# Token rows of the next expert by an indirect DMA and transposes, in place of products with the selection

## The diff under test

When the second layer's input is normalized, GpSimd stores its 256 rows to a tensor in HBM (`rows_of_x`). For each next expert TensorE multiplies `sel` with the token numbers (`find_tokens`), VectorE copies the 128 numbers to `token_at` as integers (`read_tokens`), and GpSimd issues an indirect DMA which reads those rows into `xn[:, 0, :]`. TensorE transposes them (`turn_rows`), at the places where it did the gather before. Only the gather of expert 0 is left as products. The split of `xn`, which is done in place, waits for the stores. In the branch for few tokens VectorE makes `sel` one operation earlier, and the numbers go through bank 6; in the other branch they go through bank 2, and TensorE waits until they are read.

```diff
+        "token": (row + P * np.arange(2)[None, :]).astype(np.float32),
...
+        token_at = sb("token_at", [P, 1], I32)
+        rows_of_x = nc.dram_tensor("normed_rows", (T, D), F32).ap()
...
@@ GpSimd, after the inverse roots
+                else:
+                    for t in range(TT):
+                        pool.wait_ge(xn_done, TT * 3 + t + 1)
+                        pool.dma_start(rows_of_x[t * P:(t + 1) * P, :], xn[:, t, :]).then_inc(rows_stored, 16)
+                    pool.wait_ge(rows_stored, 16 * TT)
+                    for e in range(E):
+                        pool.wait_ge(gathered, 2 * e + 2)
+                        pool.wait_ge(index_ready, e + 1)
+                        pool.indirect_dma_start(out=xn[:, 0, :], out_offset=None, in_=rows_of_x[:, :],
+                                                in_offset=bass.IndirectOffsetOnAxis(ap=token_at[:, 0:1], axis=0)).then_inc(rows_loaded, 16)
...
@@ TensorE, unit
                     if name == "moe":
                         pe.wait_ge(sig_done, count(un, NCH, NCH))
-                        gather(e + 1, 0)
+                        turn_rows(e, 0)
...
                     project("gate", ch)
+                    if name == "moe" and ch == 1:
+                        pe.wait_ge(hid_done, count(un, NCH, 1))
+                        find_tokens(e, 2)
+                        pe.wait_ge(index_ready, e + 1)
                     project("up", ch)
...
+            def turn_rows(e, b0):
+
+                pe.wait_ge(rows_loaded, 16 * (e + 1))
+                for k in range(KD):
+                    last = pe.transpose(ps[:, b0 + k // 4, (k % 4) * P:(k % 4 + 1) * P], xn[:, 0, k * P:(k + 1) * P], ident)
+                    if k % 4 == 3:
+                        last.then_inc(gathered, 1)
+
+            def find_tokens(e, b):
+
+                pe.wait_ge(sel_ready, e + 2)
+                for t in range(TT):
+                    last = mm(ps[:, b, 0:1], sel[:, t, :].bitcast(F32), const("token")[:, t:t + 1], t == 0, t == TT - 1)
+                last.then_inc(index_found, 1)
...
@@ TensorE, few_tokens
                     products("up", ch)
+                    if ch == 0:
+                        pe.wait_ge(free[6], e + MOE_FIRST[6])
+                        find_tokens(e, 6)
...
                     if ch == GATHER_AT:
                         for b in (4, 5):
                             pe.wait_ge(free[b], e + MOE_FIRST[b])
-                        gather(e + 1, 4)
+                        turn_rows(e, 4)
...
@@ VectorE
+            def read_tokens(e, b):
+
+                dve.wait_ge(index_found, e + 1)
+                dve.tensor_copy(token_at[:, 0:1], ps[:, b, 0:1]).then_inc(index_ready, 1)
...
                         dve.wait_ge(xn_high, t + 1)
+                        dve.wait_ge(rows_stored, 16 * TT)
                         dve.tensor_tensor(xnl[:, t, :], xn[:, t, :], xnh[:, t, :].bitcast(F32), ALU.subtract).then_inc(xn_low, 1)
...
                         with dve.If(has_few(dve, e)):
+                            select(e + 1)
                             low_moe(5, e)
-                            select(e + 1)
+                            read_tokens(e, 6)
                             hidden(un, 0, few=True)
...
                             low_moe(7, e)
+                            read_tokens(e, 2)
                             low_moe(8, e)
```

More of the change, by code:

```diff
@@ L499, in build_trunk @@
         gathered = sem("tokens_gathered")
+        rows_stored = sem("normed_rows_stored")
+        rows_loaded = sem("token_rows_loaded")
+        index_found = sem("token_numbers_in_psum")
+        index_ready = sem("token_numbers_ready")
         xg_ready = sem("gathered_tokens_ready")
```

## What the kernel has to compute

```python
def moe_swiglu(h, w_router, w_gate, w_up, w_down):
    b, l, d = h.shape
    xf = h.reshape(b * l, d)                       # 256 x 1024
    logits = (xf @ w_router).astype(jnp.float32)
    top_val, top_idx = lax.top_k(logits, TOP_K)    # 2 of 8
    probs = jax.nn.softmax(top_val, axis=-1)
    combine = jnp.sum(jax.nn.one_hot(top_idx, N_EXPERTS, dtype=jnp.float32) * probs[..., None], axis=1)
    out = jnp.zeros_like(xf)
    for e in range(N_EXPERTS):                     # w_gate[e], w_up[e]: 1024 x 1408, w_down[e]: 1408 x 1024
        out = out + combine[:, e:e + 1].astype(xf.dtype) * swiglu(xf, w_gate[e], w_up[e], w_down[e])
    return out.reshape(b, l, d)
```

## Where the time went without the edit

| | |
|---|---|
| median of 3 runs | 1181.3 us (1181.03 to 1181.64) |
| the profiled execution: its time, its span | 1179.78 us, 1177.9 us |
| busy over the span: PE, DVE, ACT, POOL | 1091.0 (93%), 812.5 (69%), 657.2 (56%), 314.4 us (27%) |
| HBM read, written | 285.86 MB, 1.05 MB; 244 GB/s over the span |
| DMA queues' share of 16 engines: q1 (hardware), q0 (software) | 63.8%, 6.3% |

### Its profile

How to read it: one execution, slowest core, us unless ns; L and a number is a source line. 1 busy time by engine, 2 the same in 40 slices (tenths; PEclk the granted TensorE clock), 3 DMA queues, 4 the chain that set the end, 5 groups by cost and what they waited for, 6 DMA issues and landing times.

```text
span 1177.9 us, 17581 instructions
## 1 busy us (share of the span) xinstructions
PE 1091.0 (93%) x6742; PEld 967.8 (82%) x6743; DVE 812.5 (69%) x853; ACT 657.2 (56%) x706; POOL 314.4 (27%) x269
## 2 busy tenths in 40 slices
PE   2598999999999998999999699799999999999996
PEld 2488989879988996798998578799787878788885
DVE  5764886869777866336238577545588898979796
ACT  2435765553333435357664557434578777868773
POOL 1677587711000003985675100000000000000000
PEclk9999998999999998999999679899999999999998
DMA  9986586359887986454345248556589898989892
GB/s 339 355 268 223 189 282 248 108 178 349 289 313 265 334 291 214 156 182 141 114 155 179 72 170 290 196 158 204 202 309 352 291 356 294 346 305 333 317 318 89
DMA packets 138426, 287.81 MB, mean 244 GB/s; under 512 B 10084, under 2 KB 61436, under 8 KB 138108
## 3 DMA queue, kind: packets, MB, share of 16 engines
q1 hardware_dynamic: 128444, 260.43, 63.8%
q0 software_dynamic: 6832, 26.22, 6.3%
q10 hardware_dynamic: 3088, 0.28, 0.2%
HBM read 285.86 MB, written 1.05 MB: 244 GB/s over the span
## 4 chain that ended last, share of the span: by engine, by line
PE 78%; DVE 8%; POOL 5%; ACT 4%; issue 2%; DMA 2%; SPq 0%; DVEq 0%; ACTq 0%; POOLq 0%
PE ps L865 76%; POOL wl L643 4%; DVE acc L1756 3%; ACT wh L1436 1%; DMA ring<-in_w_in 1%; PE ps L1171 1%; DMA ring<-in_w_down_dense 1%; PE ps L923 1%; DVE big L1916 1%; DVE wl L643 1%; DMA bias<-in_b_ada 0%; DVE x L1932 0%; ACT xn L1627 0%; ACT big L1410 0%; POOL rstd L827 0%
## 5 line engine op out<-in xcount | busy, mean ns | idle before, releaser
L1436 ACT ACTIVATE wh<-ring 128x2048 fp32r<-128x2048 f32 (+2 forms) x144 | 262.0, 1826 | 175.9 <-DMA ring<-in_w_up_dense 34.2
L643 POOL TENSOR_TENSOR wl<-ring,wh 128x512 fp32r<-128x512 f32 (+2 forms) x192 | 258.5, 1383 | 137.4 <-ACT wh L1436 130.3
L865 PE MATMUL ps<-hTh,wl 128*128 128x256 f32 x976 | 273.8, 281 | 0.0
L643 DVE TENSOR_TENSOR wl<-ring,wh 128x2048 fp32r<-128x2048 f32 (+1 forms) x96 | 207.0, 2186 | 55.4 <-ACT wh L1436 55.4
L865 PE MATMUL ps<-hTh,wh 128*128 128x256 f32 x760 | 216.1, 284 | 1.8 <-DVE hTl L1736 1.7
L643 DVE TENSOR_TENSOR wl<-ring,whx 128x2048 fp32r<-128x2048 f32 (+2 forms) x90 | 183.1, 2050 | 45.4 <-ACT whx L1436 45.4
L865 PE MATMUL ps<-hTl,wh 128*128 128x256 f32 x760 | 213.6, 281 | 0.0
L1436 ACT ACTIVATE whx<-ring 128x2048 fp32r<-128x2048 f32 (+2 forms) x92 | 158.0, 1726 | 60.2 <-DMA ring<-in_w_gate_dense 27.4
L865 PEld LDWEIGHTS ps<-hTh,wl 128*128 128x128 f32 x976 | 187.1, 192 | 0.0
L825 POOL TENSOR_SCALAR var<-ss 128x1 f32<-128x1 f32 (+1 forms) x17 | 4.6, 269 | 554.0 <-ACT xn L1403 553.8
L865 PEld LDWEIGHTS ps<-hTh,wh 128*128 128x128 f32 x760 | 145.1, 191 | 5.1 <-issue 4.1
(11 more groups left out here) (262 smaller groups left out, 2059.4 us busy)
## 6 DMA issues: line engine op xcount, KB each, us to landing
ring<-in_w_down_moe SPq DMA_DIRECT2D x40, 1024.0 KB, 4.9
ring<-in_w_in SPq DMA_DIRECT2D x36, 1024.0 KB, 6.1
ring<-in_w_gate_moe SPq DMA_DIRECT2D x32, 1024.0 KB, 7.2
ring<-in_w_up_moe SPq DMA_DIRECT2D x32, 1024.0 KB, 6.4
ring<-in_w_ada SPq DMA_DIRECT2D x24, 1024.0 KB, 7.6
ring<-in_w_ada POOLq DMA_DIRECT2D x24, 1024.0 KB, 6.9
ring<-in_w_gate_moe SPq DMA_DIRECT2D x16, 768.0 KB, 4.5
ring<-in_w_up_moe SPq DMA_DIRECT2D x16, 768.0 KB, 4.5
```

The lines of the kernel that those rows point to most:

```text
L643: last = eng.tensor_tensor(low_of(key)[:, c], ring[:, slot(key), c], high_of(key)[:, c].bitcast(F32), ALU.subtract)
L865: return pe.matmul(o, a, b, start=start, stop=stop, **kw)
L1436: act.activation(high_of(key), ring[:, slot(key), 0:width(key)], ACT.Copy).then_inc(high, 1)
```

## A guess before measuring

The prediction took TensorE to bound the expert stage, with the DMA close behind. Its terms summed as 1181.3 - 17.5 (TensorE) + 2 (DMA) + 0.5 (stores) = 1166.3 us; it predicted 1166 us, range 1160 to 1178.

## Timing with the edit

The kernel now needs 0.82% more time.

The changed kernel is slower: 1190.5 us median (1189.7 to 1191.9, 4 runs) beside 1181.2 us (1179.7 to 1181.6, 4 runs) before, ratio 1.0082 (95% interval 1.0065 to 1.0100). The profiled execution took 1190.46 us, its span is 1188.7 us (before 1177.9).

A forecast was written before the change was run, and what follows sets the result against it.

The forecast's parts named there:

- The work taken off TensorE: Expert stage, TensorE: 32 products with the selection (3.52 us) removed per expert, 8 transposes (1.2 us at most) added.
- The sum: Total saving on TensorE over the eight experts, entered as 17.5 us from a working of 16 to 18 us.
- its saving of 2 us per expert: Expert stage: TensorE gives back about 2.0 us per expert after transposes and token-number products.
- a DMA near its limit: Five later experts: bursts near full DMA occupation cost 0.3 to 0.5 us each, 2 us in all.
- The term for the token numbers: Expert stage, TensorE: two one-column products that find the token numbers, estimated at 0.3 us from the product step.
- The row transfers: Each expert's row load: 16 us of products to land in, against a 7.3 us median for weights; DMA cost 2 us.
- The forecast's 17.4 and 0.5 MB: DMA per expert: rows of 0.5 MB added to 17.4 MB, given as 17.8 MB needing 50.8 us at full occupation.
- The stores: Before the routing: the split of xn waits for the stores of normalized rows, costing 0 to 2 us, taken as 0.5.
- The rival named in the prediction: Expert stage: rows land after the 16 us, 4 us late per expert, 32 us lost, 1196 us; chance of slower 0.13.

## Afterwards

### Why the prediction was wrong

It forecast 1166 us, 1.3% faster; measured were 1190.5 us, 0.8% slower. The main cause of the measured outcome is the way to the token numbers. With all buffers in their old places and the products merely replaced by transposes (of whatever stands in the row buffer), the kernel is faster, 0.9917 of before (1171 us). With the token numbers found and read as well, and the selection made earlier for them, still without row transfers, it is 1.0026 of before (1183 us): about 13 us lost, more than the transposes gain. The rest is smaller. With 1181 us as 1:

| step, in this order | ratio reached | effect |
|---|---|---|
| transposes in place of products, rows stored | 0.9917 (0.9888 to 0.9947) | -9.8 us |
| token numbers: products, copy, waits | 1.0026 (1.0000 to 1.0053) | +12.9 us |
| row transfers | 1.0055 (1.0032 to 1.0077) | +3.4 us |
| buffers from x on moved by 32 bytes | 1.0082 (1.0065 to 1.0100) | +3.2 us |

The last two have overlapping intervals and are sizes rather than proofs. The profiled executions give the same order. From the copy that starts the routing to TensorE's last instruction they took 496.4 us before, then 489.5, 502.6, 505.9 and 507.2 us down the table: -6.9, +13.1, +3.3 and +1.3 us. With the buffers moved by 64 bytes the token numbers cost 10.7 us (0.9976 to 1.0067) and the row transfers 5.9 us (1.0067 to 1.0117).

Point by point:

- **The work taken off TensorE was right.** The gather's 3.52 us became 0.79 us of transposes (forecast: at most 1.2). The sum took 17.5 us for the eight, near the better end of its working, which gives 16 to 18.
- **That it would all show was wrong.** The prediction took TensorE to bound the stage and its saving of 2 us per expert to come off, less 2 us in all for a DMA near its limit. With the transposes alone an expert with few tokens took 52.8 us in place of 53.7: 0.9 us saved of the 2.7 us. TensorE was 99% busy before, but that was no proof that it was alone at the limit. The gather had stood between the products of one chunk and the gate products of the next. Its 3.5 us had covered ScalarE, whose instructions run in order. These are ScalarE's lines in one later expert, before and with the transposes alone (all buffers in place); the experts start on TensorE at 1006.15 and 998.41:

```profile
1037.39 1.92 ACT L1436 ACTIVATE wh<-ring 128x2048 fp32r<-128x2048 f32 x1 [1.88 <-DMA ring<-in_w_down_moe]
1039.21 2.89 ACT L1452 ACTIVATE big<-ps,modc 128x128 f32<-128x128 f32 x8
1042.88 0.49 ACT L1488 ACTIVATE big<-ps 128x384 f32<-128x384 f32 x1 [0.78 <-PE ps L865]
```

```profile
1029.80 1.91 ACT L1467 ACTIVATE wh<-ring 128x2048 fp32r<-128x2048 f32 x1 [1.99 <-DMA ring<-in_w_down_moe]
1031.61 2.89 ACT L1483 ACTIVATE big<-ps,modc 128x128 f32<-128x128 f32 x8
1034.36 0.53 ACT L1519 ACTIVATE big<-ps 128x384 f32<-128x384 f32 x1
```

  The high part of a down weight comes first, behind that weight's load, then the scaling of the gathered tokens, then the Silu of the next hidden values. The high part stands at 31.2 and 31.4 us after the expert's start: it did not move, as the load did not come earlier. Before, the Silu then waited 0.78 us for TensorE's products; with the transposes alone TensorE is ahead, the Silu waits for nothing but its turn, and a down product waits for the hidden values:

```profile
985.14 0.47 PE L881 MATMUL ps<-wh,hidh 128*128 128x512 f32 x1 [0.94 <-DVE hidl L2045]
```

  This is read from the traces; no run took that order away.
- **The term for the token numbers was the step that failed.** It was priced as two one-column products, 0.3 us, from TensorE's step alone. The trace shows four instructions of 0.47 us in all, and before them a wait of about 1 us (0.97 us in the changed kernel, 1.13 us with the buffers in their old places), because VectorE makes the selection only after it has split the next weights and added the previous expert's sums; in the kernel before it was first needed by the gather, 14 us after it was made. In the changed kernel the product after the first of these lines would have started at 970.13:

```profile
969.90 0.39 PE L882 MATMUL ps<-whx,xgl 128*128 128x512 f32 x1
971.10 0.61 PE L882 MATMUL ps<-cst,sel 128*128 128x1 f32 x4 [0.81 <-DVE sel L2033]
971.57 0.48 PE L882 MATMUL ps<-whx,xgh 128*128 128x512 f32 x1
```

  The delay is not made up within the expert: the period went from 52.7 to 54.2 us. With the small products one block later no wait for the selection is left, and the time fell from 1.0026 to 0.9975 of before, about 6 us of the 13. The other half was not taken apart by a run. In the trace with the small products later TensorE still waits 2.5 us per later expert, in place of 1.8 with the transposes alone, and has the small products to do as well. Nor was the whole change, with its row transfers, run in that order, so whether it would beat the kernel before is open.
- **The row transfers: the size was nearly right, the mechanism partly.** Forecast was 2 us, measured about 3.4 us. (The forecast's 17.4 and 0.5 MB add up to 17.9 MB and 51.0 us of full occupation rather than 17.8 and 50.8, which changes nothing.) The rows took 12.3 us from issue to landing, not 7.3, but TensorE never waited for them. They cost by delaying weight loads, and unevenly: with buffers in place the later experts took 54.2, 54.2, 55.9 and 54.1 us with the row transfers and 54.2, 54.2, 54.1 and 54.5 us without. With buffers in place ScalarE waited 3.4 to 4.3 us in all per later expert for the last two loads of `up` weights when the rows were transferred, and 1.6 to 2.9 us when they were not. In a long expert of the changed kernel it waited 3.85 us for a load of `up` weights, where at the same place of the kernel before it waited 1.60 us:

```profile
988.38 1.49 ACT L1475 ACTIVATE wh<-ring 128x1536 fp32r<-128x1536 f32 x1 [3.85 <-DMA ring<-in_w_up_moe]
```

```profile
977.70 1.49 ACT L1436 ACTIVATE wh<-ring 128x1536 fp32r<-128x1536 f32 x1 [1.60 <-DMA ring<-in_w_up_moe]
```

  The Trainium skill (DMA: Bandwidth & Descriptors, "SWDGE vs HWDGE vs iDMA") says that transfers issued by GpSimd and by the hardware queues sit in different internal queues of the same DMA engines, which serve them in turn. The trace agrees as far as it goes: the indirect DMA of that expert began at 974.06 us, took GpSimd 7.26 us, and the weight load was late behind it.
- **The stores were priced at 0.5 us and cost nothing:** ahead of the routing VectorE had idled 4.87 us for TensorE, and now idles 1.29 us for the stores and still 1.15 us for TensorE. That the routing starts at 670.90 us in both profiles is luck: its input was done 2.36 us later in the changed kernel, and the router's products, at a higher granted clock (0.78 against 0.50), took 4.65 us in place of 6.99 us.
- **The places of the buffers were not in the prediction at all.** Two unused constant columns in the kernel before, which move x and all behind it by 32 bytes, made it 1.0113 of before (1.0074 to 1.0151) with the step of a 512-column product at 0.233 us in place of 0.229. In the changed kernel the same move is worth only about 3 us, perhaps because there the waits take up part of what the products lose, which was not tested. Moved by 64 bytes the change took 1.0117 of before.
- **The rival named in the prediction**, rows landing too late for the transposes, did not happen: it had the right sign and the wrong wait.

### What to carry to other kernels

An operation that is small in busy time is priced by what it waits for at the place where it is put: look up when the engine that feeds it (here VectorE's selection) is ready, and put it behind that moment. When work is taken off an engine that is 99% busy, check what the others do in that time, for it may be the time in which an in-order queue catches up with the loads; its freed time then turns into a wait. And a change that adds even a few bytes of constants ahead of the operands of TensorE is to be timed with the buffers left in their places, or the move is measured with it.

### What the runs showed of the hardware

- The step between pipelined fp32r products of 512 columns, at a granted clock of 1.00, depends on where the operands stand in SBUF: in the experts with few tokens 0.229 us in the original places, 0.233 us with x and the buffers behind it 32 bytes later, 0.228 us at 64 bytes later. For 256 columns the steps in the expert with many tokens were 0.113, 0.118 and 0.120 us. The place does not settle it alone. In the original places both the fast and the slow step occur, each over whole stretches: the kernel before took 0.113 us for 256 columns in that expert and 0.118 us between 260 and 340 us, and the whole change with the buffers in their old places took 0.118 us in the first half of that expert, 0.113 us in the second, and 0.233 us for 512 columns around 408 us. Moved by 32 bytes, the step was the slow one in every stage. What chooses between the two, and which operand it is, was not tried. The Trainium skill (SBUF — State Buffer, "Operand start alignment") asks that an operand starts at a multiple of its element size; all places here do, and so they are equally allowed, but the trace shows that they are not equally fast.
- GpSimd took 7.1 to 7.3 us for the indirect DMA of 128 rows in the last six experts, but 3.0 us in the first, which has few tokens like them, and 2.3 us in the expert with many:

```profile
787.27 2.31 POOL L873 DMA_INDIRECT xn<-normed_rows,token_at  x1 [82.04 <-DVE token_at L2084]
862.00 7.26 POOL L873 DMA_INDIRECT xn<-normed_rows,token_at  x1 [72.41 <-DVE token_at L2084]
```

  The Trainium skill (SBUF — State Buffer, "SBUF: two separate sides") says that GpSimd cannot write a DMA's descriptors while VectorE runs an operation in a mode with two ports, since that locks it out of the port pair that they share. Whether VectorE's splits of weights run in such a mode is not seen in the trace. They ran beside the short indirect DMAs too (for 6.68 us from 702.04 us, where the first one took GpSimd 2.97 us from 702.26 us), so they do not explain the difference by themselves, and its reason stays open.
